# The second mixer's heads reordered: values first, one set of statistics, an output projection begun by pairs of inputs

## The diff under test

Values are projected first, then keys, queries and output gate; queries, gate and everything per query have 258 tokens, not 272. Values are transposed by a task of their own (`mlv`) beside the keys and queries. `mls` then goes head by head: scores, weights and products of a head for all chunks (the first query chunk has 2 tokens left). It is spawned after 16 of the 24 dense tiles (before: after 8). The statistics of all chunks and heads are taken in one set of instructions after the last product, with the normalising multiplications split over DVE, ACT and POOL. The output gate is copied out, and its sigmoid is applied later, in pairs of tiles. The output projection's first three tiles are worked side by side, two input blocks (one head) at a time, each as soon as its head is there; the other five follow one by one.

The core of the diff follows. Lines that it removes are in the listing above; the change to the helpers `mix_sums`, which take the same order of blocks, and the feeds of the other engines are left out. The four `mls` are those of TensorE, ScalarE, VectorE and GpSimd, in this order.

```diff
 LATE = T - N - 2
+NQ = N + 2
+QT = [(LATE, 2), (16, 128), (144, 128)]
+BACK = [(0, 0), (0, 1), (1, 0), (0, 2), (1, 1), (1, 2), (0, 3), (1, 3)]
...
+        def in_turn(K, cuts=()):
+            for a_, b_ in zip(cuts, cuts[1:]):
+                yield from ((m, k) for m in range(3) for k in range(a_, b_))
+            yield from ((m, k) for m in range(3 if cuts else 0, KD) for k in range(K))
+        PAIRS = (0, 2, 4, 6, 8)
...
+        mq = al(4, NQ)
         mkk = al(4, T)
         mv = al(8, T)
...
+        og = al(8, NQ)
...
+        KQ = [max(o, LATE) for o, P in TT]
+        WD = [al(4, T - q) for q in KQ]
+        ed = [[al(T - q) for q in KQ] for _ in range(2)]
+        hh = al(3, 4, 257)
         hT = mixT
...
+        hH, hL = al(8, NQ, r=True), al(8, NQ, r=True)
...
+            def mlv():
+                for c, (o, P) in enumerate(TT):
+                    for hf in range(2):
+                        yield from room(bg, 1)
+                        b = bg.get("mvt", hf, c)
+                        w.wait_ge("mva", 7)
+                        w.wait_ge("mvd", 6)
+                        for x in range(4):
+                            t = tr(psum[b][0:P, x * 128:(x + 1) * 128], mv[:, 4 * hf + x, o:o + P])
+                        t.then_inc(*inc(("mvt", hf, c)))
+                        bg.put(b, ("vt", hf, c))
+                        yield 0.5
+                done.add(("mlv",))
             def mls():
...
+                def running(h):
+                    b = bg.get("mb", h)
+                    w.wait_ge("MM")
+                    mm(psum[b][:, 0:NQ], ident[0:4, h:h + 1].broadcast_to([4, 128]), MM[0:4, LATE:T]).then_inc(*inc(("mb", h)))
+                    bg.put(b, ("fm2", h, 2))
                 yield 0.3
                 b = bg.get("cct")
                 w.wait_ge("cc")
                 w.wait_ge("mrow")
                 for c, (o, P) in enumerate(TT):
                     tr(psum[b][0:P, c * 8:c * 8 + 4], cc[0:4, o:o + P])
+                for c, (o, P) in enumerate(QT):
                     t = tr(psum[b][0:P, c * 8 + 4:c * 8 + 8], mrow[0:4, o:o + P])
                 t.then_inc(*inc(("cct",)))
+                running(0)
+                yield 0.1
                 bg.put(b, ("mtok", 2))
+                yield from room(bg, 1)
+                running(1)
+                yield 0.1
+                yield from until("mlv")
                 for h in range(4):
...
+                    yield from room(bg, 2)
+                    bs = [bg.get("mqk", h, 0), bg.get("mqk", h, 1)]
+                    w.wait_ge("mqa", 3)
+                    w.wait_ge("mkd", 3)
                     for c, (o, P) in enumerate(TT):
...
+                        n = T - KQ[c]
+                        t = mm(psum[bs[c > 0]][0:P, 256 * (c == 2):256 * (c == 2) + n], mkk[:, h, o:o + P], mq[:, h, KQ[c] - LATE:NQ])
+                        if c != 1:
+                            t.then_inc(*inc(("mqk", h, c)))
+                    bg.put(bs[0], ("WD", h, 0))
+                    bg.put(bs[1], ("WD", h, 2))
+                    yield 0.1 if h < 2 else 0.8
+                    if h < 2:
+                        yield from room(bg, 1)
+                        running(h + 2)
+                        yield 0.8
+                    for ci, (oi, Pi) in enumerate(QT):
+                        yield from room(bg, 1)
                         b = bg.get("pr", ci, h)
                         w.wait_ge("vt", 1, 2)
                         w.wait_ge("vt1")
+                        w.wait_ge("WD", h, 2)
                         for cj in range(ci + 1):
...
+                            Pj = TT[cj][1]
+                            t = mm(psum[b][0:Pi, 0:257], WD[cj][0:Pj, h, oi - KQ[cj]:oi - KQ[cj] + Pi], vt[0:Pj, cj, h, :], cj == 0, cj == ci)
                         t.then_inc(*inc(("pr", ci, h)))
                         bg.put(b, ("hh", ci, h))
...
+                        yield 0.1
+                yield 0.8
+                yield 0.8
+                for late, h in BACK:
+                    if late:
+                        done.add(("mlh", h))
+                        yield 0.1
+                        continue
+                    yield from until("og", 2 * h + 1)
+                    yield from room(bg, 2)
+                    for x in range(2):
+                        b = bg.get("hb", h, x)
+                        w.wait_ge("hnd", h)
+                        w.wait_ge("hn" if h < 2 else "hnp", h)
+                        for ci, (oi, Pi) in enumerate(QT):
+                            t = tr(psum[b][:, oi - LATE:oi - LATE + Pi], hh[0:Pi, ci, h, x * 128:(x + 1) * 128])
+                        t.then_inc(*inc(("hb", h, x)))
+                        bg.put(b, ("hT", h, x))
+                    yield 0.1
                 done.add(("mls",))
             def mlstm():
                 lend()
                 borrow(2)
                 need = lambda k, part="lo": norm_ready("mln", k, part)
...
+                late = both(aH[:, :, LATE:T], aL[:, :, LATE:T], NQ)
                 gate_key = lambda c0: lambda k: ("ml_w_in", 0, "pad", k * 128, c0, 4)
+                part = lambda name, c0, m0, m1, rhs, n, freed: dense(name, ("ml_w_in", 0), [c0 + 128 * m for m in range(m0, m1)], KD,
+                                                                     rhs, n, need, freed, m0=m0)
                 yield from lead([(("li",), gate_key(3072), [("lia",)]), (("lf",), gate_key(3076), [("lfa",)]),
...
+                                 (("mlv", 0), lambda k: ("ml_w_in", 0, k * 128, 1024, 128), [("mvd", 0)])], both(aH, aL), T, need)
+                yield from part("mlv", 1024, 1, 8, both(aH, aL), T, lambda m: [("mva" if m % 2 else "mvd", m)])
+                spawn(("mlv",))
+                yield from part("mlk", 512, 0, 4, both(aH, aL), T, lambda m: [("mkd", m)])
+                yield from part("mlq", 0, 0, 4, late, NQ, lambda m: [("mqa", m)])
                 repay()
                 spawn(("mls",))
...
+                d = part("mlo", 2048, 0, 8, late, NQ, lambda m: [("oga", m)])
+                for m in range(8):
                     for k in range(KD):
                         next(d)
                         if k == KD - 1:
...
+                            done.add(("og", m))
                         yield
                 for _ in d:
                     pass
+                borrow(2)
+                bs = [fg.get("ml", m) for m in range(3)]
+                for m, k in in_turn(KD, PAIRS):
+                    if m >= 3:
+                        break
+                    yield from until("mlh", k // 2)
+                    h, l, end = take(128, ("ml_w_out", 0, k * 128, 128 * m, 128))
+                    w.wait_ge("hL", k // 2)
+                    t = mm3(psum[bs[m]][:, 0:NQ], h, l, (hH[:, k, :], hL[:, k, :]), k == 0, k == KD - 1)
+                    signal(t, end, *([("tile", "ml", m)] if k == KD - 1 else []))
+                    if k == KD - 1:
+                        fg.put(bs[m], ("nsc", "ml", m))
+                    yield
                 yield from until("mls")
                 give_back()
...
+                yield from mix_sums("ml", ("ml_w_out", 0), KD, both(hH, hL, NQ), NQ, lambda k, part="lo": None, first=3)
+                repay()
...
             def mls():
...
+                    for ci, (oi, Pi) in enumerate(QT):
+                        w.wait_ge("hh", ci, h)
...
+                a(f8[:, :, 0, :], hh[:, :, :, 256], ACT.Abs).then_inc(*inc(("pab",)))
+                w.wait_ge("pf", 0)
+                a(f8[:, :, 4, :], f8[:, :, 4, :], ACT.Sqrt, bias=V("eps", 0), scale=1.0 / 256).then_inc(*inc(("pq",)))
+                yield
+                for h in range(2):
+                    w.wait_ge("pf", 1)
+                    x = hh[:, 1, h, 0:256]
+                    a(x, x, ACT.Copy, scale=f8[:, 1, 5, h:h + 1]).then_inc(*inc(("hn", h)))
+                yield
+                for late, h in BACK:
+                    s = slice(2 * h, 2 * h + 2)
+                    if late:
+                        w.wait_ge("hT", h, 1)
+                        a(hH[:, s, :], hT[:, s, 0:NQ], ACT.Copy).then_inc(*inc(("hH", h)))
+                    else:
+                        w.wait_ge("oga", 2 * h + 1)
+                        a(og[:, s, :], og[:, s, :], ACT.Sigmoid).then_inc(*inc(("ogs", h)))
+                    yield
...
+                for m in range(8):
+                    for k in range(KD):
+                        feed.take(128)
+                        if k == KD - 1:
+                            w.wait_ge("tile", "mlo", m)
+                            a(og[:, m, :], ps("mlo", m)[:, 0:NQ], ACT.Copy).then_inc(*inc(("oga", m)))
+                        yield
+                yield from mix_sums("ml", KD, NQ, 40, PAIRS)
...
+            def mls():
+                def weights(h):
+                    w.wait_ge("mb", h)
+                    w.wait_ge("ld2")
+                    for c, (o, P) in enumerate(TT):
```

(238 more changed lines are left out.)

148 lines of the change are left out of this document (29 added, 119 removed).

## The program it belongs to

```python
proj = h @ w_in                       # q 512 | k 512 | v 1024 | o gate 1024 | gates 8
gates = 15 * tanh((proj[..., o4:] + gate_b) / 15)
b = cumsum(log_sigmoid(gates[..., 4:])); li = gates[..., :4]
D = b[:, None] - b[None, :] + li[None, :]          # masked to j <= i
m_t = max over j of D                              # running maximum
wD = exp(D - m_t) * (q @ k.T)                      # per head, q scaled by 128 ** -0.5
num = wD @ v;  den = wD.sum(-1)
hh = num / maximum(abs(den), exp(-m_t))
hh = rms_norm(hh, norm_w) * sigmoid(o)             # per head, 256 wide
mix = hh.reshape(L, 1024) @ w_out
```

## Where the time went without the edit

| what | value |
|---|---|
| median of 3 runs | 1675.16 us (1673.52 to 1675.84) |
| the profiled execution, its own time | 1676.21 us |
| its span in the trace | 1674.1 us |
| PE busy | 1597.6 us, 95% |
| DVE busy | 1112.6 us, 66% |
| ACT busy | 946.5 us, 57% |
| POOL busy | 344.0 us, 21% |
| mean granted TensorE clock | 0.942 |

### Its profile

One profiled execution on the slowest core, in us unless ns is written; L12 is line 12 of the kernel. 1 busy time (PEld: TensorE's weight loads), 2 busy tenths in 40 slices (PEclk: granted clock), 3 DMA queues, 4 the chain that ended last, 5 costly groups with the idle time before them and its releaser, 6 DMA issues.

```text
span 1674.1 us, 35078 instructions
## 1 busy us (share of the span) xinstructions
PE 1597.6 (95%) x14211; PEld 1496.7 (89%) x14211; DVE 1112.6 (66%) x2282; ACT 946.5 (57%) x2003; POOL 344.0 (21%) x405
## 2 busy tenths in 40 slices
PE   6998999998999999999899999999999999999998
PEld 5987987798889999896789999898999998899998
DVE  3876686566588864664769984766766656676664
ACT  6753564456256654454547664546676554567754
POOL 3331222233033322000303430200301210031010
PEclk9997896999799999898779999999999999999999
DMA  4420221134265554342236675544445555454452
GB/s 166 150 78 3 82 85 51 40 114 138 78 201 176 175 171 148 102 150 88 88 101 195 190 217 183 188 152 150 149 130 164 182 197 164 149 167 132 153 170 89
DMA packets 64977, 230.41 MB, mean 138 GB/s; under 512 B 7313, under 2 KB 9489, under 8 KB 64817
## 3 DMA queue, kind: packets, MB, share of 16 engines
q1 hardware_dynamic: 59792, 217.67, 41.6%
q0 software_dynamic: 4160, 8.98, 1.8%
q10 hardware_dynamic: 864, 1.52, 0.3%
HBM read 222.91 MB, written 5.24 MB: 136 GB/s over the span
## 4 chain that ended last, share of the span: by engine, by line
PE 78%; DVE 12%; ACT 5%; issue 3%; DMA 1%; POOL 1%; ACTq 0%; SPq 0%; DVEq 0%; POOLq 0%
PE ps L602 76%; DVE splitL L2210 4%; DVE arena L2218 2%; PE ps L606 2%; ACT splitH L1630 1%; DVE mixT L2215 1%; ACT arena L1635 1%; DVE arena L2215 1%; ACT L1635 1%; ACT arenaR L1635 1%; ACT sq L1635 1%; DVE arena L2226 1%; DMA ring<-wst 1%; POOL sq L3007 0%; DVE rst L2230 0%
## 5 line engine op out<-in xcount | busy, mean ns | idle before, releaser
L2210 DVE TENSOR_TENSOR splitL<-ring,splitH 128x512 fp32r<-128x512 f32 x767 | 564.1, 764 | 235.0 <-ACT splitH L1630 225.8
L602 PE MATMUL ps<-aH,splitH 128*128 128x272 f32 (+2 forms) x2232 | 662.5, 298 | 14.8 <-ACT aH L1635 8.2
L602 PE MATMUL ps<-aH,splitL 128*128 128x272 f32 (+2 forms) x2232 | 640.9, 288 | 0.0
L602 PE MATMUL ps<-aL,splitH 128*128 128x272 f32 (+2 forms) x2232 | 626.4, 286 | 0.0
L1630 ACT ACTIVATE splitH<-ring 128x512 fp32r<-128x512 f32 x824 | 479.7, 622 | 126.1 <-PE ps L602 116.0
L602 PEld LDWEIGHTS ps<-aH,splitH 128*128 128x128 f32 x2232 | 429.7, 193 | 35.6 <-issue 21.2
L602 PEld LDWEIGHTS ps<-aH,splitL 128*128 128x128 f32 x2232 | 430.0, 193 | 0.0
L602 PEld LDWEIGHTS ps<-aL,splitH 128*128 128x128 f32 x2232 | 420.4, 191 | 0.4
L602 PE MATMUL ps<-arenaR,splitH 128*128 128x256 f32 (+2 forms) x1856 | 353.8, 291 | 9.7 <-DVE arenaR L2215 8.0
L602 PEld LDWEIGHTS ps<-arenaR,splitH 128*128 128x128 f32 x1856 | 295.2, 193 | 12.5 <-issue 8.4
L602 PE MATMUL ps<-arenaR,splitL 128*128 128x256 f32 (+2 forms) x928 | 266.7, 287 | 0.0
(11 more groups left out here) (195 smaller groups left out, 1283.9 us busy)
## 6 DMA issues: line engine op xcount, KB each, us to landing
ring<-wst SPq DMA_DIRECT2D x412, 512.0 KB, 3.8
mem_scratch<-arenaR POOLq DMA_DIRECT2D x16, 128.0 KB, 4.3
arenaR<-mem_scratch POOLq DMA_DIRECT2D x4, 512.0 KB, 7.8
rel_scratch<-arena POOLq DMA_DIRECT2D x8, 255.5 KB, 4.5
arena<-x SPq DMA_DIRECT2D x2, 512.0 KB, 5.3
arena<-mem POOLq DMA_DIRECT2D x2, 512.0 KB, 4.4
arena<-rel_scratch POOLq DMA_DIRECT2D x1, 1024.0 KB, 9.3
out<-arena ACTq DMA_DIRECT2D x4, 256.0 KB, 2.0
```

Of the source, the lines that this page charges most:

```text
L602: return pe.matmul(out, lhsT, rhs, start=start, stop=stop)
L2210: dve.tensor_tensor(lo, raw, hi.bitcast(F32), ALU.subtract).then_inc(*inc(("lo_dve", q)))
```

## On the chip

Change in run time: -0.98%.

The changed kernel takes 1660.24 us (median of 4, 1654.70 to 1661.76) against 1675.50 us of the kernel before in the same runs (1673.52 to 1678.38): ratio 0.9902, 95% interval 0.9874 to 0.9929, about 15 us faster. Of the profiled executions the span went from 1674.1 to 1657.2 us.

A forecast was written before the change was run, and what follows sets the result against it. TensorE was taken to set the pace up to 781.0 us, then a chain of small steps. Terms: -31.3 + 6.3 - 1.8 + 10.5 + 2.2 + 1 = -13.1 us; 5 us more gain made -18: 1657 us, range 1646 to 1668.

The forecast's parts named there:

- the products and the tail would go under the gate's tiles: The last chunk's products move under the gate's dense tiles at full clock; the heads' chain may end before those tiles.
- in-order waiting would not eat the gain: TensorE waiting inside the background steps, with eight gate tiles to hide under, was only the slower case; slower had 0.05.
- the 1.8 us for fewer tokens: Fourteen tokens fewer in 12 dense tiles of 24 matmuls were to take off 1.8 us.
- The strongest way to slower: Each head's steps run one after another, TensorE waits, 31.3 us stays and 6.3 us is added: about 1681 us; slower 0.05.
- where the dense tiles end: Dense tiles were taken to end at 780.98 us, leaving 31.3 us until 812.28 us, to be removed.
- The exposed stretch: From the end of the dense tiles to 812.28 us, nearly without dense tiles on TensorE: 31.3 us to be removed.
- the price of the products under the gate: The last chunk's products, 12.56 us before, come back under the gate's dense tiles as about half, 6.3 us.
- the tail that stays: One normalisation tail stays exposed after the last product: 8.8 us before, estimated 10.5 us with a late sigmoid ahead.
- 5 us for hiding and clock: Gain allowed for the heads' chain ending before the gate's tiles and a shorter fall of the clock: 5 us for both.
- the pairs: At the output projection, statistics of three tiles that end together were to cost 1 us more.

## Looking back

### Why the prediction was right, and where its terms were off

The prediction was 1657 us (range 1646 to 1668), an 18 us gain. The kernel took 1660.24 us, 15 us less than before, and in the traces the mixer's stage, from its first dense tiles to the feed-forward, became 18.2 us shorter. The mechanism was right; several terms of its sum were off and cancelled by luck.

**Main cause.** The heads' scores and products are now issued in pieces between the gate's dense tiles, with the statistics under these tiles too, so that TensorE goes on to dense matmuls between the pieces and runs both at full clock. Before, 20 of the 24 products and everything behind them followed the last gate tile, and 36.4 us passed until the projection ran at full pace; after, 1.8 us, while the stretch up to the last gate tile, with the heads' work in it, grew by only 14 us. Two runs show it on the changed kernel itself. With the heads held back until the last gate tile and all else as in the change, the kernel took 1674.40 us, ratio to before 0.9991 (0.9970 to 1.0012): no gain left. With the four heads ahead of the gate tiles but in one block, it took 1674.69 us, ratio 0.9983 (0.9961 to 1.0006): the heads' matmuls took 33.6 us at a clock of 0.50 instead of 18.3 us at 1.00. So in the new form place and spacing are both needed.

**How much is form.** The old chunk-wise form with a third buffer for the heads' values and its products in pieces under the gate took 1668.03 us, ratio 0.9945 (0.9924 to 0.9967), with 10.8 of the 18.2 us in its trace. The other 7.4 us lie with the new form as a whole, which was not taken apart further; about 1.9 us of them are the tokens that it leaves out (288 dense matmuls, 0.119 instead of 0.126 us apart). In the old one the last chunk's statistics and three ways back still leave 16.6 us behind the last dense matmul, in the new one 1.8 us. Nor is all of the 10.8 us place: the third buffer and the order of chunks alone, with 20 products still behind the gate, took 1672.12 us, ratio 0.9970 (0.9950 to 0.9990), an interval that overlaps this one. How much spacing under the gate adds in the old form is not shown by the times.

**Right:** that the products and the tail would go under the gate's tiles, that in-order waiting would not eat the gain, and the 1.8 us for fewer tokens (dense matmuls of the gate 0.126 us apart before and 0.119 us after, 1.9 us for 288). The strongest way to slower, with TensorE waiting inside the heads' steps and about 1681 us, did not come about with the change's spacing. With the heads in one block 15.3 us of the 18.2 us stage gain were lost, but not in the way that was feared: TensorE waited only 2.3 us there, and its matmuls themselves took 15.3 us longer, at a clock of 0.50. That a row of heads can lower the clock was not among the prediction's dangers.

**Off: where the dense tiles end.** The prediction took 780.98 us as their end, from the chain of waits, which joins all matmuls of one line into one row. The dense tiles ended at 775.9 us, and the rest were eight products. The exposed stretch was 36.4 us, not 31.3 us.

**Off: the price of the products under the gate.** It was put at 6.3 us, for twelve products at full clock. In fact 20 moved. Spread between gate tiles, six products took 3.54 us (the last head's row), which makes 11.8 us for 20. This error and that of the exposed stretch nearly cancel, by luck: -31.3 + 6.3 is -25.0, -36.4 + 11.8 is -24.6.

**Off: the tail that stays.** What stays exposed of statistics, scaling and transposition was put at 10.5 us, less 5 us for hiding and clock. Measured were 1.8 us from the last dense matmul to the projection, and 2.9 us of transpositions of three heads ahead of the last four blocks of the gate (from 785.31 us to the next dense matmul at 788.25 us): 4.7 us in all, near the 5.5 us net.

**Off: the pairs.** The output projection's first three tiles, worked side by side in pairs of input blocks, were given 1 us of cost for statistics that come together. With these tiles one after the other instead the stage was 2.0 us shorter and the kernel took 1655.43 us, ratio to before 0.9866 (0.9844 to 0.9887; the change's is 0.9874 to 0.9929, so a gain is not shown by the times). With the pairs TensorE waits for GpSimd's sums at the end of the projection and its clock falls sooner there, and nothing is gained at its start, since the transpositions of all heads stand ahead of it in TensorE's program anyway.

**The clock.** In the traces it is at 1.00 where products alternate with dense matmuls (750 to 760 us of the kernel after) and at 0.50 in the block of heads. The Trainium skill ("TensorE: Matmul & The Clock Gate", Part 1: The HAM clock gate) says that half rate is the default and that activity of the array releases it. The trace agrees on the two levels, 1.00 and 0.50, and in the changed kernel dense matmuls brought the clock back (0.50 over 744 to 747 us, 1.00 from 748 us). It also shows that "busy" in the profile does not tell them apart: the block at 0.50 counts 10.00 us busy in 10.

**Open:** what in a block lets the clock fall. A wait of TensorE is not needed. In the old kernel with all 24 products in one block no wait stood ahead of them, they began at 1.00 at 764.85 us, and the clock fell between 769 and 770 us; in the changed kernel it fell at 744 us behind transpositions, running maxima and scores, with TensorE counted as busy throughout. But in the old kernel with only the third buffer and the new order of chunks, 20 products in a row kept 1.00 for 11.86 us. No run shows what sets these apart.

### What to carry to other kernels

Ask of a background chain not only how long it is but ahead of which foreground work its instructions stand, and put it there in pieces: the same heads cost 18.3 us between dense tiles, and 33.6 us in one block. A row of the chain of waits that joins instructions of one line can hide where one kind of work ends; the timeline of that stretch tells. Starting a consumer in pieces gained nothing here, as its inputs are all issued ahead of it, and it bunched the work that follows.

### Hardware behaviour that was not expected

In the changed kernel the clock also fell for a short time inside a stretch of dense matmuls: after the first scores, dense matmuls from 744.3 to 747.1 us were 0.215 us apart, and 0.12 us from 747.5 us on, with TensorE counted as busy throughout. And twelve products of before, behind a 3 us wait in which the clock fell to 0.50, took 12.70 us, where 20 with no wait ahead of them, with a third buffer for the heads' values, took 11.86 us at 1.00.
